# Output products inside the last sample softmax, chunks turned a round early, four turn banks and finer waits

**Profiler page.** The page is one execution under the profiler, slowest core; times in us unless marked ns, Lnnn a source line. Parts: engine busy times, 40 slices in busy tenths (PEclk is TensorE's granted clock), DMA queues, the critical chain, the costliest instruction groups (busy, mean ns, idle before and its releaser), DMA issues.

```text
span 2282.4 us, 30325 instructions
## 1 busy us (share of the span) xinstructions
PE 2207.1 (97%) x11170; PEld 1704.4 (75%) x11170; DVE 1214.6 (53%) x2943; ACT 640.4 (28%) x1498; POOL 262.1 (11%) x499
## 2 busy tenths in 40 slices
PE   8999999888999999999999899999999999999999
PEld 7655657666678888888888685667888888888887
DVE  1016786555167676767622522243587767676323
ACT  2005775444123222222000220334322222220002
POOL 1002000000002222222000000230022222220000
PEclk9999999999899999999999999999999999999999
DMA  8136303885222232222222212222232223222223
GB/s 198 43 93 192 89 2 86 223 210 148 48 74 75 74 97 88 74 74 83 84 76 91 84 38 73 57 74 69 75 114 74 74 74 105 81 74 74 90 76 108
DMA packets 205812, 207.56 MB, mean 91 GB/s; under 512 B 40394, under 2 KB 192178, under 8 KB 205410
## 3 DMA queue, kind: packets, MB, share of 16 engines
q1 hardware_dynamic: 201650, 187.87, 28.8%
q0 software_dynamic: 4016, 17.75, 2.3%
HBM read 194.23 MB, written 19.69 MB: 94 GB/s over the span
## 4 chain that ended last, share of the span: by engine, by line
PE 92%; DVE 4%; issue 2%; ACT 2%; DMA 0%; DVEq 0%; SPq 0%; ACTq 0%
PE PS L2478 54%; PE PS L2358 4%; PE PS L2329 3%; PE PS L1462 3%; PE PS L1376 3%; PE PS L2445 3%; PE PS L1415 2%; PE PS L1601 2%; PE PS L690 2%; PE PS L618 2%; PE PS L2298 1%; PE PS L641 1%; PE PS L607 1%; PE PS L678 1%; PE PS L704 1%
## 5 line engine op out<-in xcount | busy, mean ns | idle before, releaser
L2478 PE MATMUL PS<-HT,ring 128*128 128x272 f32 x1536 | 374.6, 394 | 6.9 <-DVE HT L3072 5.7
L2478 PEld LDWEIGHTS PS<-HT,ring 128*128 128x128 f32 x1536 | 292.6, 191 | 67.9 <-issue 7.6
L2478 PE MATMUL PS<-arena,ring 128*128 128x272 f32 x1392 | 341.8, 392 | 0.0
L2478 PEld LDWEIGHTS PS<-arena,ring 128*128 128x128 f32 x1392 | 264.3, 190 | 54.5
L2783 ACT ACTIVATE arena<-arena,CB,CW 128x560 f32<-128x560 f32 x128 | 109.1, 854 | 377.4 <-DVE arena L3132 312.9
L2478 PE MATMUL PS<-arena,CONST 128*128 128x272 f32 x768 | 191.7, 392 | 0.0
L2478 PE MATMUL PS<-arena 128*128 128x272 f32 x768 | 191.3, 392 | 0.0
L3147 DVE SCALAR_TENSOR_TENSOR arena<-arena,CW 128x560 f32<-128x560 f32 x256 | 187.4, 790 | 0.0
L2478 PEld LDWEIGHTS PS<-arena,CONST 128*128 128x128 f32 x768 | 145.9, 190 | 30.1
L2478 PEld LDWEIGHTS PS<-arena 128*128 128x128 f32 x768 | 145.8, 190 | 30.0
L3314 POOL COPY arena<-arena 128x16 f32<-128x16 f32 x128 | 50.7, 396 | 625.3 <-DVE arena L3132 527.2
(11 more groups left out here) (463 smaller groups left out, 3403.8 us busy)
## 6 DMA issues: line engine op xcount, KB each, us to landing
ring<-in_w_ffn_up SPq DMA_DIRECT2D x64, 1024.0 KB, 6.6
ring<-in_w_ffn_down SPq DMA_DIRECT2D x32, 1024.0 KB, 5.3
ring<-in_cache_nsa_kv SPq DMA_DIRECT2D x128, 128.0 KB, 3.5
arena<-in_cache_nsa_kv SPq DMA_DIRECT2D x56, 256.0 KB, 6.9
ring<-in_w_ml_in SPq DMA_DIRECT2D x12, 1024.0 KB, 6.3
arena<-in_cache_nsa_win SPq DMA_DIRECT2D x16, 512.0 KB, 5.6
out_nsa_win_sample<-in_cache_nsa_win POOLq DMA_DIRECT2D x8, 1016.0 KB, 19.1
ring<-in_w_nsa_in SPq DMA_DIRECT2D x6, 1024.0 KB, 5.9
```

The source lines that it names most:

```text
L2478: last = mm(PS[:, bank, 0:HALF], lhs[:, k, :], rhs(k), start=(first and k == 0), stop=(done and k == 3))
```

**Old kernel.**

| | before |
|---|---|
| median of 3 runs (lowest to highest) | 2282.12 us (2278.91 to 2283.22) |
| the profiled execution's own time | 2284.13 us |
| its span | 2282.4 us |
| PE busy | 2207.1 us, 97% |
| DVE busy | 1214.6 us, 53% |
| ACT busy | 640.4 us, 28% |
| POOL busy | 262.1 us, 11% |
| mean granted TensorE clock | 0.988 |
| sample rounds, first turn to first output product | 371 to 593.1 us |

**Task.**

```python
def nsa_sample(h, cache_kv, page_table, win_buf, w_in, w_out, w_cmp1, w_cmp2, cmp_pos, slopes):
    q, kv, gates = nsa_project(h, w_in)
    past = cache_kv[page_table].reshape(B, past_len, 4, NSA_KV_HEADS, HEAD_DIM)
    full = jnp.concatenate([past.astype(kv.dtype), kv[:, :, :4]], axis=1)
    kc, vc, c_end, ks, vs, ov = nsa_context(full, w_cmp1, w_cmp2, cmp_pos)
    ...
    o = nsa_core(q, gates, tq, kc, vc, c_end, ks, vs, ov, wfull[:, :, 0], wfull[:, :, 1], sw, slopes)
    return o @ w_out, kv[:, :, :4], wfull[:, T:]

# nsa_core, per sample row and head: three softmaxes and their value products
    pc = masked_softmax(sc, dist_c >= 0)                 # compressed blocks
    oc = einsum('bghtj,bjgd->btghd', pc, vc)
    imp = einsum('bghtj,jn->bgtn', pc, ov)               # importance, then top_k of the blocks
    ps = masked_softmax(ss, dist_s >= 0);  osel = einsum('bghtn,bgtnd->bghtd', ps, vg)
    pw = masked_softmax(swin, window);     ow = einsum('bghts,bsgd->btghd', pw, vw)
    return g[..., 0:1] * oc + g[..., 1:2] * osel + g[..., 2:3] * ow
```

**Modification.**

- The last round's PE work takes in the first 16 matmuls of the output product, column tiles 0 and 1 of the prompt half: 4 ahead of the sum over the peers, 4 after the turn of the window's probabilities, 8 after the turn of the selected ones. They write banks 2 and 3; the banks of all the layer's output products are renumbered to suit.
- The output product waits for the samples' last head copies only ahead of its second half.
- The first two chunks of the next round are turned and copied ahead of the row scores instead of after the block scores.
- Key turns, head turns and the second request's chunk turns may also use banks 4 and 5, whichever of the four was used longest ago.
- The window's value products begin once the window's four probability blocks are copied; the compressed ones come after them. The selected value products wait for each half's copy by itself.
- In the prompt's attention the copy of a finished head pair moves from the fourth unit of a round to its ninth.
- The loads for the FFN wait for a later output product, as two of them now run early.

```diff
         def turn_names():
+            early = lambda n: fill_names(n)[0][0:2] if n < NP2 else []
             first, rest = fill_names(0)
-            names = first + rest
+            names = first + rest + early(1)
...
+        def four_banks(name):
+            return name[0] in "ko" or (name[0] == "a" and name[2] == 1)
+
+        TURN_BANK, TURN_LAST, used = [], [], {}
+        for k, name in enumerate(TURN):
+            banks = (0, 1, 4, 5) if four_banks(name) else (0, 1)
+            bank = min(banks, key=lambda b: used.get(b, -1))
+            TURN_BANK.append(bank)
+            TURN_LAST.append(used.get(bank))
+            used[bank] = k
...
+        def out_bank(idx, m):
+            return (m + 2 * (idx == 1)) % 4
...
             def turn_ready(k):
-                if k >= 2:
-                    pe.wait_ge(s_jd, TURN_D[k - 2])
-                    pe.wait_ge(s_ja, TURN_A[k - 2])
+                last = TURN_LAST[k]
+                if last is not None:
+                    pe.wait_ge(s_jd, TURN_D[last])
+                    pe.wait_ge(s_ja, TURN_A[last])
...
             def values_window(p):
-                copied(TURN["x", p])
+                copied(TURN["w", p])
...
-                for j in range(-1, 5):
+                for j in range(6):
+                    if j == 4:
+                        copied(TURN["x", p])
...
             def values_selected(p):
-                copied(TURN["y", p])
...
                 for j in range(9):
+                    if j in (0, 4, 8):
+                        copied(TURN["y", p] if j == 8 else TURN["t", p, j // 4])
...
             def second_batch(n, heads_of):
...
+                if n + 1 < NP2:
+                    turn_chunk(n + 1, 0, 0)
+                    turn_chunk(n + 1, 0, 1)
                 row_scores(n)
...
                 if more:
-                    turn_chunk(n, 0, 0)
-                    turn_chunk(n, 0, 1)
                     hidden(n, 0, 0)
+                    turn_chunk(n, 0, 2)
+                    hidden(n, 0, 1)
+                else:
+                    out_part(0, range(0, 4))
                 peer_sums(p)
...
                 turn_window(p)
...
+                else:
+                    out_part(0, range(4, 8))
                 values_window(p)
...
                 turn_selected(p)
+                if not more:
+                    out_part(1, range(0, 8))
                 values_selected(p)
...
-                if p % NU == 3 and p > NU and p < NP:
+                if p % NU == 8 and p > NU:
                     heads_out(p // NU - 1)
...
-                sp.wait_ge(s_mm, (M_AO0, M_MO0)[l] + 1)
+                sp.wait_ge(s_mm, (M_AO0 + 3, M_MO0 + 1)[l])
...
+            def out_part(m, ks):
+                arrived(W_AO)
+                for k in ks:
+                    last = mm(PS[:, out_bank(1, m), 0:HALF], R[:, W_AO % RING, k, m * P:(m + 1) * P], OT[:, k, half(0)],
+                              start=(k == 0), stop=(k == KT - 1))
+                    if k == KT - 1:
+                        last.then_inc(s_mm, 1)
...
             def out_product(w0, idx, ready):
-                for s, n in ready:
-                    pe.wait_ge(s, n)
                 for h in range(2):
+                    if h == (idx == 1):
+                        for s, n in ready:
+                            pe.wait_ge(s, n)
                     for m in range(8):
                         i = 8 * h + m
+                        if idx == 1 and i < 2:
+                            continue
```

More of the change, by code:

```diff
@@ L457, in turn_names @@
         def turn_names():
+            early = lambda n: fill_names(n)[0][0:2] if n < NP2 else []
             first, rest = fill_names(0)
-            names = first + rest
+            names = first + rest + early(1)
             for p in range(NP2):
                 first, rest = fill_names(p + 1) if p + 1 < NP2 else ([], [])
-                names += first[0:6] + [("w", p), ("x", p)] + first[6:8] + [("t", p, 0), ("t", p, 1), ("y", p)]
-                names += rest[0:7] + [("o", p)] + rest[7:]
+                names += first[2:6] + [("w", p), ("x", p)] + first[6:8] + [("t", p, 0), ("t", p, 1), ("y", p)]
+                names += rest[0:7] + [("o", p)] + rest[7:] + early(p + 2)
             return names
@@ L573, in nsa_loads, with nsa_pe @@
                 pages = after
-        def nsa_pe(pe):
+        def nsa_pe(pe, out_part):
             mm, tr = nc.tensor.matmul, nc.tensor.transpose
@@ L677, in turn_chunk @@
                         q = 2 * gp + c
-                        last = tr(PS[:, k % 2, q * P:(q + 1) * P],
+                        last = tr(PS[:, TURN_BANK[k], q * P:(q + 1) * P],
                                   rows_at(n, b)[:, a_, c * 256 + gp * P:c * 256 + (gp + 1) * P], ident)
@@ L703, in turn_keys @@
                            else WBK[b][:, j, (q - 4) * P:(q - 3) * P])
-                    last = tr(PS[:, k % 2, j * P:(j + 1) * P], src, ident)
+                    last = tr(PS[:, TURN_BANK[k], j * P:(j + 1) * P], src, ident)
                 last.then_inc(s_jp, 1)
@@ L763, in turn_window @@
                 for j in range(4):
-                    last = tr(PS[:, k % 2, j * P:(j + 1) * P], SP_[:, 1056 + j * P:1056 + (j + 1) * P], ident)
+                    last = tr(PS[:, TURN_BANK[k], j * P:(j + 1) * P], SP_[:, 1056 + j * P:1056 + (j + 1) * P], ident)
                 last.then_inc(s_jp, 1)
@@ L767, in turn_window @@
                 turn_ready(k)
-                tr(PS[0:SMP, k % 2, 0:P], SP_[:, 1568:1600], ident)
-                tr(PS[0:NCMP, k % 2, P:2 * P], SP_[:, 1600:1663], ident).then_inc(s_jp, 1)
+                tr(PS[0:SMP, TURN_BANK[k], 0:P], SP_[:, 1568:1600], ident)
+                tr(PS[0:NCMP, TURN_BANK[k], P:2 * P], SP_[:, 1600:1663], ident).then_inc(s_jp, 1)
             def turn_selected(p):
@@ L776, in turn_selected @@
                     for j in range(4):
-                        last = tr(PS[:, k % 2, j * P:(j + 1) * P], SP_[:, (4 * hf + j) * P:(4 * hf + j + 1) * P], ident)
+                        last = tr(PS[:, TURN_BANK[k], j * P:(j + 1) * P], SP_[:, (4 * hf + j) * P:(4 * hf + j + 1) * P], ident)
                     last.then_inc(s_jp, 1)
@@ L780, in turn_selected @@
                 turn_ready(k)
-                tr(PS[0:SMP, k % 2, 0:P], SP_[:, 1024:1056], ident).then_inc(s_jp, 1)
+                tr(PS[0:SMP, TURN_BANK[k], 0:P], SP_[:, 1024:1056], ident).then_inc(s_jp, 1)
             def values_window(p):
-                copied(TURN["x", p])
+                copied(TURN["w", p])
                 for b in range(2):
                     pe.wait_ge(s_wbv[b], 16 * (p + 1))
-                for j in range(-1, 5):
+                for j in range(6):
+                    if j == 4:
+                        copied(TURN["x", p])
                     for b in range(2):
                         out, cols = PS[64 * b:64 * b + 64, 6, 0:256], slice(64 * b, 64 * b + 64)
[L790 to L793, removed]
+                        if j < 4:
+                            last = mm(out, SPT[:, 8 + j, cols], WBV[b][:, j, :], start=(j == 0), stop=False)
+                        elif j == 4:
+                            last = mm(out, SPT[0:NCMP, 14, cols], VC2[b][0:NCMP, :], start=False, stop=False)
                         else:
@@ L815, in turn_heads @@
                 for gp in range(2):
-                    last = tr(PS[:, k % 2, gp * P:(gp + 1) * P], OP[:, gp * P:(gp + 1) * P], ident)
+                    last = tr(PS[:, TURN_BANK[k], gp * P:(gp + 1) * P], OP[:, gp * P:(gp + 1) * P], ident)
                 last.then_inc(s_jp, 1)
@@ L845, in nsa_pe @@
                 if more:
-                    turn_chunk(n, 0, 0)
-                    turn_chunk(n, 0, 1)
                     hidden(n, 0, 0)
+                    turn_chunk(n, 0, 2)
+                    hidden(n, 0, 1)
+                else:
+                    out_part(0, range(0, 4))
                 peer_sums(p)
                 if more:
-                    turn_chunk(n, 0, 2)
-                    hidden(n, 0, 1)
+                    turn_chunk(n, 0, 3)
+                    hidden(n, 0, 2)
                 importance(p)
                 if more:
-                    for a_ in (3, 4, 5):
+                    for a_ in (4, 5):
                         turn_chunk(n, 0, a_)
@@ L943, in chunk_copy @@
                     act.wait_ge(s_f1, t - 2)
-                for g2, dst, src in turned_pair(t, k % 2):
+                for g2, dst, src in turned_pair(t, TURN_BANK[k]):
                     if g2 == 0 or turn_engines(("a", n, b, a_)) == "A":
@@ L952, in key_copy @@
                 dst = KTB[b][:, q // 2, 512:1024] if q < 4 else KTW[b][:, 1, :]
-                copy(dst, PS[:, k % 2, :]).then_inc(s_ja, 1)
+                copy(dst, PS[:, TURN_BANK[k], :]).then_inc(s_ja, 1)
             def exps(p, r, br):
@@ L963, in probs_copy @@
                 act.wait_ge(s_jp, k + 1)
```

(34 more changed lines are left out.)

**Predicted.** The prediction took PE to bound the kernel in the sample rounds and output product. It summed 6.5 us for the last round, 8 us for waits and 1 us for smaller ones to 15.5 us: 2266.6 us, range 2258 to 2276.

**Outcome.** New time over old: 0.9888, so faster.

| | before | after |
|---|---|---|
| median (lowest to highest) | 2282.18 us (2278.91 to 2283.22) | 2255.78 us (2253.34 to 2259.05) |
| span of the profiled execution | 2282.4 us | 2252.6 us |

The ratio after to before is 0.9888, with a 95% interval of 0.9870 to 0.9905: 26.4 us faster, where 15.5 us were forecast.

The account below looks back on a forecast made before the run.

Parts of the forecast that it names:

- that last term: Last sample round and the output product behind it: moved products, earlier window products, head copies and clock, counted as 6.5 us.
- What bounds the kernel there, PE: Sample rounds and output product: PE bounds, busy 20.17 of 23.90 us in a softmax stretch and 33.20 of 33.20 us behind.
- The waits in the sample rounds: Rounds before the last: two thirds of 12.1 us of PE waits saved, 8 us, plus 1 us for smaller waits of turns.
- the three waits aimed at: Rounds before the last: PE waits of 5.4, 3.4 and 3.3 us, targets of early chunks, four banks and finer value waits.
- The moved head copy gives nothing.: Prompt's attention: moving the copy of a finished head pair was counted as no gain.
- the later loads for the FFN give nothing: Loads for the FFN, made to wait for a later output product: counted as no gain.
- The moved output products: Last round: 16 output products at 0.229 us each move in, taking 3.7 us off the solid output-product stretch.
- That they fill idle time for free: Last round, PE busy 19.46 of 26.60 us: the 16 moved products were counted with no cost there.
- The clock: Last round, mean granted clock 0.68: fully kept up by the fill some 5 us more, counted as 1.5 us.
- The window products: Last round: the window's value products start about 1 us earlier.
- Head copies: Output product behind the last round: it no longer waits for head copies, 0.5 us.
- The way to the other side: Sample rounds: early chunks delay softmax, transfers fall behind; four rounds lose 3 us each, last gains 4: 2290 us; slower 0.04.

**Why the prediction was right in its direction and wrong in its size.**

It said 15.5 us faster, and the kernel became 26.4 us faster (2282.18 to 2255.78 us). The main cause of the gain is that PE no longer idles in the sample rounds of the attention: the three middle rounds went from 160.34 to 146.30 us, 14.0 us, with the time in which PE waits in a round going from 6.6 to 2.6 us. Where no transfer is waited for, such a round took 53.45 us before and 48.65 us after. With the early turned chunks put back to their old place alone it took 51.00 us; with two banks for the turns in place of four, 50.08 us; with the value products waiting for all copies, 49.57 us. That is 2.35, 1.43 and 0.92 us a round, in sum 4.70 of the 4.80 us that a round lost: three parts that hardly overlap.

Against the forecast, by stretches of the two traces: 14.7 us came in the sample rounds ahead of the last one, where 9 were counted; 3.6 us in the prompt's attention, where none were; 11.4 us in the last round and the output product, where 6.5 were. (The four parts named for that last term, 3.7, 1, 0.5 and 1.5 us, add up to 6.7.)

**What bounds the kernel there, PE.** Right. Over the whole span PE's idle time fell by 20.1 us and its busy time by 9.7 us (2207.1 to 2197.4), together the 29.8 us between the traces.

**The waits in the sample rounds (counted: 8 us of 12.1, and 1 us for smaller ones).** Too low; measured 14.0 us, and 0.7 us more ahead of the first row scores. The step that failed is "PE, ahead of its old schedule, will then wait for the softmax on DVE", for which a third of the 12.1 us was taken off. It hardly does. In the three middle rounds the three waits aimed at went from 10.0 to 0.9 us. What is left of waits for DVE is 3.4 us at the turn of the window's probabilities, for a chunk copy that stands behind the block selection, and 1.7 us just after it; at these two places PE had waited for ACT before, 3.7 us in all, so 1.4 us came back. Two chunk copies also left the middle of the softmax's chain on DVE for a place ahead of it: the selection's widest operation now begins 11.80 us after the round's first long row-score matmul, and began 13.27 us after it before the change and with the chunks put back. And PE's busy time shrank by 3.1 us over three rounds (140.5 to 137.4). 1.0 us of it are 8 records that moved ahead of these rounds; the rest, 0.7 us in a round of the same records, is left out by a sum that counts waits alone. That it comes from groups which overlap with their neighbours when no wait stands ahead of them fits single rows (a hidden-layer group shows 1.03 us in a row and 1.10 us behind a wait) and was not tested by itself.

**"The moved head copy gives nothing."** Wrong, 3.6 us. The copy's place in the prompt's attention set PE's longest wait in every round of it but the first, 0.79 us in place of 0.19: a period of 20.94 us with it in the ninth unit, 21.55 us with it back in the fourth. It was dismissed without a reason, although a copy on an engine that is not the busiest one can still stand ahead of what the busiest one waits for. That the later loads for the FFN give nothing was right as far as the traces show: PE waits for none of them before or after; no run changed them alone.

**The moved output products (counted: 16 times 0.229, 3.7 us).** Right in mechanism, wrong by a factor of two in the saving: 7.2 us came off the solid stretch. 0.229 us is one matmul record; the 16 moved calls are 32 records, since each call of this type shows as two. The trace before said so: 8 calls in a loop of value products stand there as x16 records. The Trainium skill, page "FP8 and Floating Point Precision", section "TensorE Precision Notes", gives a true FP32 matmul four passes through the array. The trace agrees: a call takes 0.458 us, four times 0.115 us, and 272 columns at 2.4 GHz are an estimated 0.113 us by that page's count of passes.

**That they fill idle time for free.** Half right. They lengthened the last round by 3.2 us: with them taken out it was 22.84 us, with them 26.06 us. The eight ahead of the turn of the selected probabilities are free; the eight behind it hold up its value products by 3.64 us. Net the fill gives 4.0 us by the stretches (the medians differ by 2.0 us, with overlapping ranges). That this is close to the 3.7 us counted is luck: the saving was taken at half its size and the cost at nothing.

**The clock (counted: 1.5 us of some 5).** The fill did keep it: the granted clock was 1.00 in the last round of every kernel with fill, 0.87 and 0.85 in two without, 0.72 in the one before the change. But with all else changed this bought 0.4 us: a kernel that ran the 16 calls as mere filler needed 26.07 us for the last round, against 22.84 us without filler and with its clock at half for 6.8 us, as PE's slow products lay under DVE's softmax. In the last round before the change the clock was half for 17.0 us and lay on the path. A kernel with the same work and value waits in that round had half clock for 6.7 us and took 25.39 us: 4.2 us less, once the head wait of 0.56 us is taken off. Its own fall still cost 1.57 us, as its first value products ran at half clock and ended last. So the fall before the change cost some 5.8 us, near the 5 us that the prediction gave a fully kept clock, and it is the 1.5 us that was too little. Whether the kernel before always pays that is open: there is one trace of it. Fourteen other executions of it had a mean granted clock of 0.987 to 0.990 over the span, the traced one 0.988, the four of the changed kernel 0.990 to 0.992; that does not tell where in the span it fell.

**The window products (counted: 1 us, for an earlier start).** Right in kind. In the last round they start 12.19 us after its first long row-score matmul, and started 14.77 us after it. With the fill in place the value products' finer waits are worth 1.06 us there: with these products waiting for all copies again the round took 27.12 us in place of 26.06, with the clock at 1.00 in both.

**Head copies (0.5 us).** Right: PE waited 0.56 us for them before and no longer does.

**The way to the other side: chunks turned ahead of the row scores delay the softmax, and transfers fall behind.** The first half did not come, as every middle round was shorter. The second half began to: the next round's rows were first turned 32.2 us after their first transfer was issued (462.03 against 429.86 us), and are now wanted after 18.9 us (448.29 against 429.40 us), and PE waited for them in the first middle round 0.2, 2.1, 3.8, 1.7 and 3.3 us in five kernels with early chunks, 0 in a sixth and 0 in the one without them. That round then takes up to 55.2 us in place of 49.0. The profiled execution of the changed kernel was one where the wait was short, which fits that it lies 1.4 us below its kernel's median; that the wait explains this was not shown.

By stretches, then, the change gives 3.6 us in the prompt's attention, 14.7 us in the sample rounds up to the last one's row scores, and 11.4 us in the last round and the output product. Of the last, 4.0 us are the moved products, about 1.4 us the finer waits, 0.56 us the head wait, and about 5.4 us a clock fall that lay on the path in the one trace before (5.8 us, of which the kernel without the moved products still pays 0.4).

**What to carry to other kernels.**

Before a sum is made from a row's mean, count how many records one call of the program leaves in the trace: here two, and the saving came out twice what was counted. Filler in a gap is worth the work it takes away from behind, and only if it stands where the busiest engine would wait anyway; a low clock costs only where the slow matmuls end last, so look at what is released behind them. A short copy on an engine that is not the busiest deserves a look at its neighbours (DVE was busy 17.6 of 21.55 us in that stage): moving 0.69 us of it by five units saved 0.61 us in every period.

**What the runs showed of the hardware that was not expected.**

- The clock was at half for 17.0, 6.8 and 6.7 us in three last rounds that hold the same matmuls (the kernel before; the changed one without the moved products; and that one with the value products waiting for all copies and the head copy in its old place as well), at a granted clock of 0.50 in each. Each fall began after PE had had little to do for some us in the softmax, and PE was busy when it ended. In the third PE was idle for the first half of the fall, so a window of its busy part alone shows 4.1 us at 0.59. With the products in the gaps, where PE's longest wait was 1.54 us, the clock stood at 1.00.
- Eight chunk loads of 256 KB, issued in one go, landed 11 us and more after the last was issued (the chain of the changed kernel has 11.57 us of this wait, that of the kernel with the filler has 14.07 us), with the DMA engines busy throughout at some 200 GB/s; the median from issue to landing over the whole kernel is 7.8 us. Why the first middle round waited for them from 0 to 3.8 us in nearly equal kernels stays open.
